# Rows of x normalized directly behind each rstd, ahead of the piece's own VectorE work

## What was changed

Four places of `schedule` put the apply pieces elsewhere in the list; their number, their shapes and their operands stay. In `after_item`, which runs a carried norm, three rows are applied directly behind rstd, and the other five in the following pieces, by four or, in the embedding stage, by two. In `update_stage`, for the embedding stage alone (`ahead` is 3 there and 0 elsewhere), three rows (five, when two norms are open) are applied behind rstd and before the vector part of the same piece. In `tile_change`, 3, 4 and 1 rows are applied at three pieces in place of 4 and 4 at two.

```diff
-    def after_item(c, i, first):
+    def after_item(c, i, first, each=4):
...
             P.rstd(c.nk)
-            c.left = list(range(8))
+            for x in range(3):
+                P.apply(c.nk, x)
+            c.left = list(range(3, 8))
         elif i > first:
-            for _ in range(4):
+            for _ in range(each):
                 if c.left:
                     P.apply(c.nk, c.left.pop(0))
...
-    def update_stage(t, pieces, norm_of, lag, behind, carry, between=None, joined=None):
+    def update_stage(t, pieces, norm_of, lag, behind, carry, between=None, joined=None, ahead=0):
...
                         P.rstd(nk)
                         if nk[:3] != (0, L, "fin"):
                             left += [(nk, c) for c in range(8)]
+                        for _ in range(min(ahead + 2 if len(left) > 8 else ahead, len(left))):
+                            P.apply(*left.pop(0))
                 P.put(*post[0])
...
                 if g == 0 and t == 0:
-                    after_item(carry, d, 1)
+                    after_item(carry, d, 1, 2)
...
-        return update_stage(t, piece, nxt, 4, 1, carry, between, joined)
+        return update_stage(t, piece, nxt, 4, 1, carry, between, joined, 3)
...
-            if n in (begin + 4, begin + 5):
-                for c in range(4 * (n - begin - 4), 4 * (n - begin - 3)):
+            if begin + 3 <= n < begin + 6:
+                for c in ((0, 1, 2), (3, 4, 5, 6), (7,))[n - begin - 3]:
                     P.apply(nk, c)
```

## The computation

```python
def rmsnorm(x, g):
    xf = x.astype(jnp.float32)
    y = xf * lax.rsqrt(jnp.mean(xf * xf, axis=-1, keepdims=True) + EPS)
    return (y * g.astype(jnp.float32)).astype(x.dtype)

def trunk_layer(x, p, conv_buf, pool_buf, start, w):
    h = rmsnorm(x, w['g_ffn1'])
    x = x + 0.5 * swiglu(h, w['w_ffn1_up'], w['w_ffn1_down'])
    h = rmsnorm(x, w['g_mix'])
    z = h @ w['w_in']
    ...
    x = x + merged @ w['w_o']
    h = rmsnorm(x, w['g_ffn2'])
    x = x + 0.5 * swiglu(h, w['w_ffn2_up'], w['w_ffn2_down'])
    h = rmsnorm(x, w['g_ple'])
    x = x + jax.nn.sigmoid(h @ w['w_ple_gate']) * (p @ w['w_ple_proj'])
    return x, v_a, new_conv, new_pool
```

## Baseline

| | before |
|---|---|
| time, median of 3 runs | 3164.45 us (3161.51 to 3764.52) |
| time of the profiled execution | 3162.81 us |
| its span on the slowest core | 3161.3 us |
| TensorE busy | 3090.5 us (98%) |
| VectorE busy | 1272.3 us (40%) |
| ScalarE busy | 928.4 us (29%) |
| share of TensorE in the chain that ended last | 88% |
| granted TensorE clock, mean of each core | 0.994 to 0.997 |

### Profiler output for the unedited kernel

How to read it: one execution, slowest core, us unless ns; L and a number is a source line. 1 busy time by engine, 2 the same in 40 slices (tenths; PEclk the granted TensorE clock), 3 DMA queues, 4 the chain that set the end, 5 groups by cost and what they waited for, 6 DMA issues and landing times.

```text
span 3161.3 us, 48191 instructions; the slowest of 8 cores (3152.8 to 3161.3 us)
## 1 busy us (share of the span) xinstructions
PE 3090.5 (98%) x17152; PEld 1672.0 (53%) x17152; DVE 1272.3 (40%) x2316; ACT 928.4 (29%) x1735; POOL 201.7 (6%) x409
## 2 busy tenths in 40 slices
PE   7999999999999999999999999999999999999997
PEld 3444444444444444444466556666656655666664
DVE  2225643226214644224522474522362247553226
ACT  3115323115113423113511442321151134232114
POOL 1000000000000000000000000000000000000000
PEclk9999999999999999999999999999999999999999
DMA  8453335443443335445553342434335433334431
GB/s 162 81 108 67 61 67 94 78 83 61 81 86 61 71 60 91 87 75 109 144 92 69 57 85 56 91 68 73 65 63 88 76 64 63 69 74 81 77 71 57
DMA packets 71654, 250.18 MB, mean 79 GB/s; under 512 B 10304, under 2 KB 20608, under 8 KB 68864
## 3 DMA queue, kind: packets, MB, share of 16 engines
q0 software_dynamic: 51888, 222.98, 39.7%
q1 hardware_dynamic: 18960, 23.08, 2.4%
q10 hardware_dynamic: 576, 1.05, 0.1%
HBM read 459.93 MB, written 10.10 MB: 149 GB/s over the span
## 4 chain that ended last, share of the span: by engine, by line
PE 88%; DVE 6%; issue 2%; ACT 2%; DMA 1%; DVEq 0%; SPq 0%; ACTq 0%; POOL 0%; POOLq 0%
PE bank L101 88%; DVE sb_hT L110 2%; DVE sb_tmpB L110 1%; ACT L104 1%; DVE sb_xT L110 1%; DVE sb_lev L107 1%; DVE sb_tmpA L107 1%; DMA sb_xT<-x 1%; DMA sb_ring<-weights 0%; ACT sb_hT L104 0%; ACT sb_rstd L104 0%; ACT sb_tmpA L104 0%; DVE sb_R L107 0%; DVEq L98 0%; DVE sb_xT L107 0%
## 5 line engine op out<-in xcount | busy, mean ns | idle before, releaser
L101 PE MATMUL bank<-sb_hT,sb_ring 128*128 128x512 bf16 (+2 forms) x11200 | 2079.1, 343 | 35.6 <-DVE sb_hT L110 21.4
L101 PEld LDWEIGHTS bank<-sb_hT,sb_ring 128*128 128x128 bf16 x11200 | 1095.3, 98 | 955.2 <-issue 63.8
L101 PE MATMUL bank<-sb_R,sb_ring 128*128 128x512 bf16 (+2 forms) x5120 | 967.3, 342 | 1.2 <-DVE sb_R L107 0.8
L104 ACT ACTIVATE sb_tmpA<-bank 128x512 f32<-128x512 f32 (+2 forms) x800 | 416.9, 522 | 1374.2 <-PE bank L101 1362.9
L101 PEld LDWEIGHTS bank<-sb_R,sb_ring 128*128 128x128 bf16 x5120 | 499.7, 98 | 414.5 <-issue 3.5
L107 DVE TENSOR_TENSOR sb_R<-sb_tmpA,bank 128x512 bf16<-128x512 f32 (+2 forms) x440 | 261.3, 594 | 966.0 <-PE bank L101 904.5
L125 POOL DMA_DIRECT2D sb_ring<-weights x352 | 186.6, 535 | 2824.6 <-PE bank L101 2740.6
L104 ACT ACTIVATE sb_hT<-sb_xT 128x512 bf16<-128x512 f32 (+2 forms) x236 | 130.3, 558 | 521.4 <-DVE sb_xT L110 442.6
L107 DVE TENSOR_TENSOR sb_tmpA<-sb_tmpA,bank 128x512 f32<-128x512 f32 (+2 forms) x240 | 142.3, 593 | 224.5 <-PE bank L101 151.6
L110 DVE SCALAR_TENSOR_TENSOR sb_xT<-bank,sb_xT 128x320 f32<-128x320 f32 (+2 forms) x160 | 95.5, 597 | 303.3 <-PE bank L101 303.3
L110 DVE SCALAR_TENSOR_TENSOR sb_hT<-sb_xT,sb_vec_sb,sb_rstd 128x512 bf16<-128x512 f32 (+2 forms) x304 | 181.2, 657 | 50.4 <-ACT sb_rstd L104 50.4
(11 more groups left out here) (84 smaller groups left out, 721.5 us busy)
## 6 DMA issues: line engine op xcount, KB each, us to landing
sb_ring<-weights POOLq DMA_DIRECT2D x220, 512.0 KB, 6.5
sb_ring<-weights POOLq DMA_DIRECT2D x64, 704.0 KB, 6.4
sb_ring<-weights POOLq DMA_DIRECT2D x48, 768.0 KB, 9.4
sb_ring<-weights POOLq DMA_DIRECT2D x20, 1024.0 KB, 9.0
y<-sb_xT SPq DMA_DIRECT2D x16, 256.0 KB, 4.2
sb_xT<-x SPq DMA_DIRECT2D x12, 256.0 KB, 11.4
sb_xT<-x SPq DMA_DIRECT2D x16, 192.0 KB, 4.3
y<-sb_xT SPq DMA_DIRECT2D x16, 192.0 KB, 1.9
```

What stands on the lines that cost most here:

```text
L101: return QUIET if self.e is None else self.e.matmul(*a, **k)
L104: return QUIET if self.e is None else self.e.activation(**k)
```

## Expected

TensorE was taken to bound the kernel, with only its waits for VectorE to win back (ceiling 20.3 us). The terms 4.5 + 4 + 2 + 1 = 11.5 us gave 3153 us, range 3145 to 3160 us.

## Measured

Change in run time: -0.48%.

| | before | after |
|---|---|---|
| time, median | 3164.06 us (6 runs, 3161.51 to 3764.52) | 3148.35 us (6 runs, 3147.17 to 3744.89) |
| ratio after to before | | 0.9952, 95% interval 0.994 to 0.9963 |
| time of the profiled execution | 3162.81 us | 3149.02 us |
| its span on the slowest core | 3161.3 us | 3147.3 us |
| spans of its eight cores, median | 3156.5 us | 3142.0 us |

The kernel became half a per cent faster: 0.0048 of 3164.06 us is 15.2 us, and the interval runs from 11.7 to 19.0 us.

The account below looks back on a forecast made before the run.

Parts of the forecast that it names:

- The embedding stage of tile 0: Tile 0's embedding stage: three rows fit VectorE's idle time, sparing TensorE waits at carried and next layer's norms; 4.5 us.
- showed no such waits: Mixer and feed-forward heads: TensorE showed no waits for rows or banks there, so no gain was counted.
- The tile change: At the tile change: of 6.9 us row waits and 2.2 us for tmpA, some 4 us come back.
- The two embedding stages of tile 1: Tile 1's two embedding stages: they share the other 6 us of waits, of which 2 us were counted.
- The end: At the very end of the kernel, where VectorE finishes the final norm: 1 us more gained.
- The other side: At twelve carried norms: early rows delay the piece's product, TensorE stalls on banks about 1 us each; 3167 us.

## Looking back

### Why the prediction was right, and where its terms were wrong

**The main cause.** The kernel went from 3164.06 to 3148.35 us because VectorE normalizes three rows in the time in which it used to idle, between the end of rstd and the end of ScalarE's table load (it idled 4.2 us there in all, and the rows take 2.08 us), and so TensorE stands still for less time for banks and for rows around tile 0's two embedding stages. With these two parts alone, the carried norm and the following norm of tile 0, the kernel took 3150.78 us (12.0 of 14.5 us by the medians of the spans); the places at the heads of the next stages and at the tile change gave the other 2.5 us. That it is the idle time, and not the smaller bursts alone, shows with the carried norm spread by two rows a piece and none put directly behind rstd: 3165.21 us against 3164.28 us before, no gain, where the same norm with three rows behind rstd and two a piece took 3158.97 us, 5.7 us less than before by its ratio.

**The direction and the size.** Forecast were 3153 us and a gain of 11.5 us, from rows in VectorE's idle time behind rstd; measured were 3148.35 us and 15.2 us by the ratio. The range, 3145 to 3160 us, held it. The mechanism was right; two of the four terms of the sum were too small and one was too large.

- **The embedding stage of tile 0, forecast 4.5 us: measured 6.4 us** (2.4 us at the carried norm, 4.0 us from there over the start of layer 1). The forecast took the listed waits (2.1 + 3.2 us) as the whole price and a part of them as the gain. Three things were left out. First, the feed-forward head behind the stage: the forecast held that it "showed no such waits", and that is the step that failed. The slowest core showed none because its TensorE came late; on a core that had kept its full clock two such waits, 0.50 us, stood there already, and once the stage ahead was mended there were three, 0.82 us, and the three rows put early at the head took 1.3 us off. Secondly, a wait costs more than its listed time: see below. Thirdly, the clock: TensorE was granted half its clock (1.2 in place of 2.4 GHz) for 13.7 us per core in the kernel before, and for 6.8 us after, and here that came right behind such waits. Two cores of the kernel before over the start of layer 1 (busy us and count of each engine, then PEclk):

```profile
core 0: us, PE busy (x) PEld busy (x) DVE busy (x) ACT busy (x) POOL busy (x), PEclk, DMA share, GB/s
755.00:785.00 30.00, 26.80 (x123) 11.87 (x122) 17.80 (x28) 19.06 (x29) 2.82 (x5) 1.00 0.45 71
...
core 3: us, PE busy (x) PEld busy (x) DVE busy (x) ACT busy (x) POOL busy (x), PEclk, DMA share, GB/s
755.00:785.00 30.00, 26.79 (x116) 11.41 (x114) 18.39 (x29) 17.27 (x26) 2.82 (x5) 0.94 0.51 88
```

Core 0 kept its full clock and core 3 was granted 0.94 in the mean; between the same two instructions of ScalarE core 0 needed 50.7 us and core 3 51.5 us, so the clock's price was 0.8 us there.
- **The tile change, forecast 4 us with the bank waits ahead of it: measured 7.7 us** (2.5 at the carried norm, 5.2 behind). It is the largest miss, by the same three omissions. The waits for rows went from 15 to 7 and from 6.9 to 3.6 us, those for banks (2.2 us) went, and 1.9 us for ScalarE came. The forecast gave one source, rows of the final norm put ahead of feed-forward work. That place and its neighbours, at the heads of the next stages, gave 2.5 us when changed alone, and 2.7 of the 5.2 us are lost without them; the rows of the next tile's first norm, put behind rstd in the last embedding stage of tile 0, gave 3.0 us when the following norms alone were changed. Over the last part of this stretch the cores of the kernel before that stayed at full clock needed 33.7 us, and those granted half of it for a while 35.3 us, so the clock's price was 1.6 us there.
- **The two embedding stages of tile 1, forecast 2 us: measured 0.3 us in layer 0, and nothing in layer 1 ahead of the end.** The waits for rows, 3.1 us, did vanish, but 5.6 us of waits for ScalarE and for banks stand where 2.0 us of them stood. For 3.9 us ScalarE has only the rstd and its two table loads, and TensorE reaches that point earlier and waits there 3.44 us. The forecast had this idle time of VectorE as something to use and didn't ask what it means for TensorE's banks. With fewer rows ahead in tile 1 (two in place of five, and none or two in place of three for the next group) the kernel took 3148.02 us, the same.
- **The end, forecast 1 us: measured 1.1 us.** The last rows on VectorE, first in the kernel before, then in the kernel after:

```profile
3150.71 7.49 DVE L110 SCALAR_TENSOR_TENSOR sb_xT<-sb_xT,sb_vec_sb,sb_rstd 128x384 f32<-128x384 f32 x15
```

```profile
3141.00 3.79 DVE L110 SCALAR_TENSOR_TENSOR sb_xT<-sb_xT,sb_vec_sb,sb_rstd 128x320 f32<-128x320 f32 x8 [2.63 <-ACT sb_rstd L104]
```

Before, 15 rows in one run ended the kernel, seven of them left over from the group before; after, eight, and VectorE has to wait 2.63 us for the last rstd. The end was bound by VectorE's backlog and is now bound by the last rstd. It takes few rows: with tile 0 changed and only two rows ahead at both places here, three rows were left over, they ended before the last rstd, and the end was as short (39.3 against 39.5 us).

- **The other side, 3167 us, did not come.** It held that rows standing in VectorE's queue for rstd keep the piece's own product back. The product began at 743.65 us, right as the three rows ended, with ScalarE's sigmoid ready at 743.45 us: 0.20 us behind, and in the kernel before it began 0.17 us behind its sigmoid (742.56 and 742.39 us). It was not held back. The Trainium skill says in "TensorE: Matmul & The Clock Gate", section "Architectural detail: the array is 16× 32×32, not 1× 128×128", that the queues of ScalarE and VectorE are strictly first in, first out; by that rule the rows do block the product, and the trace agrees, since no product passes them. It costs nothing here because the sigmoid is behind the same rstd and a table load of 1.28 us in ScalarE's queue.

**What a wait costs beyond its listed time.** TensorE in the kernel before, when it lacked the last four rows of the layer's first group:

```profile
771.12 1.03 PE L101 MATMUL bank<-sb_hT,sb_ring 128*128 128x512 bf16 x4
773.10 0.38 PE L101 MATMUL bank<-sb_hT,sb_ring 128*128 128x512 bf16 x1 [0.96 <-DVE sb_hT L110]
773.77 0.38 PE L101 MATMUL bank<-sb_hT,sb_ring 128*128 128x512 bf16 x1 [0.29 <-DVE sb_hT L110]
...
776.49 0.81 PE L101 MATMUL bank<-sb_hT,sb_ring 128*128 128x512 bf16 x3 [0.29 <-DVE sb_hT L110]
```

Eight matmuls in one stream take 1.89 us and one alone 0.38, so in a stream they start (1.89 - 0.38) / 7 = 0.216 us apart. The fifth could have started at 771.98 and started at 773.10, 1.12 us late where 0.96 us is listed. Each wait so costs its listed time and 0.16 us, the part of a lone matmul that its successor would overlap. For these four it is 3.9 us in place of 3.2, and for the 15 at the tile change 2.4 us on top of 6.9. The Trainium skill has the two terms in "TensorE: Matmul & The Clock Gate". Its section "Single matmul latency" gives 398 + N cycles at 2.4 GHz for one alone, so 379 ns at 512 columns; the trace agrees, with 0.38 us. Its section "Back-to-back issue gap" gives about 216 ns between isolated neighbours, but 131 ns per matmul in a stream of weight loads and matmuls. This kernel is such a stream, and its starts lie 0.216 us apart: the measurement decides.

**How the surplus divides.** The cores of the kernel before differ in their clock while their waits are nearly alike, and that separates the two.

- At both carried norms no core was granted less than its full clock, before or after. The first went from 32.2 to 29.8 us: 2.1 us of listed waits in two places and twice 0.16 us make the 2.4 us.
- Over the start of layer 1, cores 0 and 5 of the kernel before kept their full clock (36.7 and 36.8 us) and the others had half of it for 3.4 us (37.3 to 37.6 us); after, all had the full clock (33.5 us). At full clock this stretch gained 3.2 us. Core 0's waits went from 3.7 us in six places to 1.1 us in two, and 2.6 us with four times 0.16 us make that too. The clock gave the other 0.8 us of the 4.0.
- At the tile change every core of the kernel before had some half clock: 3.4 us on four (71.2 to 71.6 us) and 10.2 us on the other four (73.8 to 74.5 us). On core 0 the 3.4 us became none and the stretch went from 71.2 to 67.5 us. Its listed waits fell by 1.4 us (6.9 to 5.5) and were six fewer, which with 0.16 us each makes 2.4 of the 3.7 us. That leaves 1.3 us; it is an estimate of the clock's part, and nothing here separates it from other causes.

```profile
PE bank L101 <- DVE sb_hT L110: 3.7, 6, 1.7
```

This line has core 0's waits in the kernel before, 755 to 805 us.

### What to carry to other kernels

Where an engine is in order and idles for a chain on another engine (here a table load, Ln, Exp and a table load back), look at what its next entry in the queue really waits for: work that needs only the chain's middle can stand ahead of an entry that needs its end, for nothing, as long as it is no longer than the gap. Price a cluster of short waits of TensorE above its listed sum, by the lone matmuls (0.16 us each here) and by the lower clock behind it (0.8 and 1.6 us where it fell here). Compare cores that kept their clock before putting a surplus down to it. And a place that shows no waits may only be behind a late stage: mend the two together (0.8 us here alone at full clock, 1.3 us behind the mended stage), but expect nothing where the next bound, here ScalarE's 3.9 us for an rstd, lies just under the one that is mended.

### What the runs showed of the hardware

- TensorE fell to half clock behind groups of single matmuls with short waits (mean granted clock 0.96 over the 46 us around them on the slowest core); and not on every core, with much the same waits (1.00 on core 0 and 0.94 on core 3 at the start of layer 1).
- Half clock for 3.4 us cost 0.8 us at the start of layer 1 (37.5 against 36.7 us), 1.6 us in the last part of the tile change (35.3 against 33.7 us) and 1.7 us at the carried norm spread by two (34.0 against 32.3 us). In the first place TensorE came later to rows that it would otherwise have waited for.
- The cost of smaller bursts alone was zero to the measurement (3165.21 against 3164.28 us), although they removed every bank wait of that stage: the wait moved to the rows, 1.68 us at one matmul, and on three of eight cores the clock fell behind it (eight matmuls in 2.71 us in place of 1.89).
